# Moving the last FFN's activations and two weight chunks by 32 bytes in SBUF

**Profile.** The page is one execution under the profiler, slowest core; times in us unless marked ns, Lnnn a source line. Parts: engine busy times, 40 slices in busy tenths (PEclk is TensorE's granted clock), DMA queues, the critical chain, the costliest instruction groups (busy, mean ns, idle before and its releaser), DMA issues.

```text
span 1038.3 us, 15900 instructions
## 1 busy us (share of the span) xinstructions
PE 1011.9 (97%) x6476; PEld 905.9 (87%) x6476; DVE 748.1 (72%) x1009; ACT 626.0 (60%) x880; POOL 357.1 (34%) x189
## 2 busy tenths in 40 slices
PE   7999999999998899999999999999999899999997
PEld 7889988888987798888888888888999698888885
DVE  5886999874587789988548666645799687666532
ACT  6776677663467477867427545444679866455531
POOL 1062176630100026665102555510176323554300
PEclk9999999999999999999999999999999899999999
DMA  9533565646341436555553755555342157555441
GB/s 351 216 126 124 225 267 193 207 139 255 130 162 41 143 122 234 212 203 203 185 185 128 255 180 203 189 181 217 128 158 98 58 182 268 171 198 203 129 155 40
DMA packets 27144, 183.45 MB, mean 177 GB/s; under 512 B 3009, under 2 KB 3137, under 8 KB 5825
## 3 DMA queue, kind: packets, MB, share of 16 engines
q1 hardware_dynamic: 26496, 181.40, 49.2%
q10 hardware_dynamic: 576, 1.05, 0.3%
HBM read 181.39 MB, written 1.05 MB: 176 GB/s over the span
## 4 chain that ended last, share of the span: by engine, by line
PE 83%; DVE 10%; ACT 4%; issue 1%; DMA 1%; SPq 0%; DVEq 0%; ACTq 0%
PE psum L329 82%; DVE wlo L1557 3%; ACT whi L1024 1%; DVE Pb L1688 1%; DVE psum L1563 1%; ACT Pb L1158 1%; DVE bias L1563 1%; DVE Y L1563 1%; DMA gain_x<-in_x 1%; DVE Pb L1560 1%; DVE QK L1563 1%; DVE G L1557 0%; DVE Cb L1563 0%; DVE st L1560 0%; DVE QR L1557 0%
## 5 line engine op out<-in xcount | busy, mean ns | idle before, releaser
L329 PE MATMUL psum<-G,whi 128*128 128x512 f32 (+1 forms) x1856 | 550.5, 358 | 7.9 <-DVE wlo L1557 7.9
L1557 DVE TENSOR_TENSOR wlo<-raw,whi 128x2048 fp32r<-128x2048 f32 (+1 forms) x170 | 388.6, 2301 | 178.7 <-ACT whi L1024 178.7
L329 PE MATMUL psum<-G,wlo 128*128 128x256 f32 x1568 | 441.9, 282 | 0.0
L1024 ACT ACTIVATE whi<-raw 128x2048 fp32r<-128x2048 f32 (+1 forms) x170 | 315.9, 1869 | 153.7 <-PE psum L329 138.3
L329 PEld LDWEIGHTS psum<-G,whi 128*128 128x128 f32 x1856 | 329.5, 189 | 61.7 <-DVE G L1563 6.5
L329 PEld LDWEIGHTS psum<-G,wlo 128*128 128x128 f32 x1568 | 296.7, 189 | 0.1
L329 PE MATMUL psum<-A,whi 128*128 128x512 f32 (+1 forms) x784 | 228.6, 354 | 0.0
L2238 POOL TENSOR_TENSOR A<-Ab,A 128x512 fp32r<-128x512 f32 x44 | 141.9, 3225 | 130.6 <-ACT A L1024 130.6
L329 PE MATMUL psum<-A,wlo 128*128 128x256 f32 x656 | 184.7, 282 | 0.0
L329 PEld LDWEIGHTS psum<-A,whi 128*128 128x128 f32 x784 | 138.3, 188 | 20.9
L2238 POOL TENSOR_TENSOR Ab<-Cb 128x512 f32<-128x512 f32 x44 | 113.2, 2573 | 107.0 <-ACT Cb L1067 106.4
(11 more groups left out here) (192 smaller groups left out, 1041.0 us busy)
## 6 DMA issues: line engine op xcount, KB each, us to landing
raw<-in_wst SPq DMA_DIRECT2D x165, 1024.0 KB, 5.0
bias<-in_bias_c SPq DMA_DIRECT2D x1, 2048.0 KB, 9.7
raw<-in_wst SPq DMA_DIRECT2D x3, 512.0 KB, 8.0
raw<-in_wst ACTq DMA_DIRECT2D x4, 256.0 KB, 6.5
out<-bias SPq DMA_DIRECT2D x4, 256.0 KB, 2.1
gain_x<-in_x SPq DMA_DIRECT2D x3, 256.0 KB, 6.7
bias<-in_bias_a SPq DMA_DIRECT2D x1, 512.0 KB, 7.8
bias<-in_invcnt SPq DMA_DIRECT2D x1, 512.0 KB, 8.0
```

The costliest lines, as they stand in the source:

```text
L329: return pe.matmul(o, a, b, start=start, stop=stop, skip_group_check=True)
L1024: return act.activation(o, i, ACT.Copy)
L1557: return dve.tensor_tensor(o, a, b, op)
```

**Starting point.**

| | before |
|---|---|
| time, median of 3 | 1039.95 us |
| time of the profiled execution | 1040.13 us |
| its span in the trace | 1038.3 us |
| TensorE matmuls (PE) busy | 1011.9 us, 97% |
| TensorE weight loads (PEld) busy | 905.9 us, 87% |
| VectorE (DVE) busy | 748.1 us, 72% |
| ScalarE (ACT) busy | 626.0 us, 60% |
| GpSimd (POOL) busy | 357.1 us, 34% |
| matmuls with A stationary (whi,A and wlo,A), mean of one | 396 and 395 ns |
| weight loads from whi, wlo / from wextra, mean of one | 188, 189 / 191 ns |
| chain that ended last: PE, DVE, ACT | 83%, 10%, 4% of the span |

**Task.**

```python
def swiglu_ffn(h, w13, w2):
    gate, up = jnp.split(h @ w13, 2, axis=-1)
    return (jax.nn.silu(gate) * up) @ w2
...
        h = rms_norm_2(x, mix_norm[l])
        proj = h @ w_in[l]
...
        x = x + y @ w_out[l]
        x = x + 0.5 * swiglu_ffn(rms_norm_2(x, ffn2_norm[l]), ffn2_w13[l], ffn2_w2[l])
    return rms_norm_2(x, final_norm)
```

**Modification.** A2 becomes a window of a room that starts where off_64 was. F3 uses a window that starts at the room's beginning, 32 bytes lower; the other FFNs use the place that they had. wextra loses the 32 bytes ahead of it; the mixer's other buffers get a filler (off_M) and stay where they were. In the change's words the F3 activations and wextra then lie at 128 modulo 256 bytes, as whi and wlo do; they lay 32 bytes higher, at 160. No instruction is added or removed.

```diff
-        sb("off_64", [P, 8])
...
-            A2 = sb("A2", [P, FT, 2, S], F32R, reg)
-            Ahi, Alo = A2[:, :, 0, :], A2[:, :, 1, :]
+            A2room = sb("A2room", [P, FT * 2 * S + 8], F32R, reg)
+            A2 = A2room[:, 8:8 + FT * 2 * S].rearrange("p (t a s) -> p t a s", t=FT, a=2)
+            A2last = A2room[:, 0:FT * 2 * S].rearrange("p (t a s) -> p t a s", t=FT, a=2)
+
+            def activations(ph):
+                a = A2last if ph == F3 else A2
+                return a[:, :, 0, :], a[:, :, 1, :]
...
             wextra = sb("wextra", [P, 6144], F32R, reg)
         with ExitStack() as reg:
+            sb("off_M", [P, 8], F32, reg)
             Mhi = sb("Mhi", [P, DT, S], F32R, reg)
...
-                        add_rows(ph, c0 + 22 + j, j, Ahi, Alo, j == 0, j == FP - 1, tiles_ready, out_free, FP, True)
+                        add_rows(ph, c0 + 22 + j, j, *activations(ph), j == 0, j == FP - 1, tiles_ready, out_free, FP, True)
...
-                    copy(Ahi[:, 2 * p:2 * p + 2, :], Ab[:, p % 2, :, :]).then_inc(s_ahi, 1)
+                    copy(activations(ph)[0][:, 2 * p:2 * p + 2, :], Ab[:, p % 2, :, :]).then_inc(s_ahi, 1)
...
-                    TT(Alo[:, 2 * p:2 * p + 2, :], Ab[:, p % 2, :, :], f(Ahi[:, 2 * p:2 * p + 2, :]), ALU.subtract).then_inc(s_alo, 1)
+                    h, l = (a[:, 2 * p:2 * p + 2, :] for a in activations(ph))
+                    TT(l, Ab[:, p % 2, :, :], f(h), ALU.subtract).then_inc(s_alo, 1)
```

**Effect.** Run time stayed within half a per cent, down by 0.21%.

The kernel after takes 1037.43 us (median of 16 runs), the kernel before 1039.85 us (16 runs): a ratio of 0.9979, 95% interval 0.9973 to 0.9986. That is 2.4 us less, 0.2%.

The account below looks back on a forecast made before the run. TensorE was taken to bound both places where the change acts. 0.98 us from the down projection and 0.18 us, partly lost, from the mixer made -1.1 us: 1038.8 us, 0.1% less, range 1036.8 to 1040.3.

Parts of the forecast that it names:

- TensorE bounds both places: Last FFN's down projection and mixer: TensorE sets the time, in the former without a gap, for 53.21 us of the wait chain.
- The new pace of the down projection, 229.6 ns, and the term of 0.98 us: Last FFN's down projection: 264 matmuls each 3.7 ns faster than 233.3 ns through cheaper weight loads, 0.98 us, all on the path.
- The mixer's 72 matmuls, 0.18 us: Mixer, products on wextra: 72 matmuls each 2.5 ns faster, 0.18 us, partly lost since VectorE ends the waits 30 us later.
- The moved writes cost nothing: Last FFN: the moved writes of A by ScalarE and GpSimd run ahead of need and add no time.
- The risk: operands at one residue collide: Last down projection: A and weights both at 128 collide, 8 ns lost on each of 264 matmuls, 1042.0 us; slower, chance 0.07.
- The rival of a clearly faster kernel: the place of A holds up the streaming itself: Last down projection: streaming nears 213.3 ns, 20 ns off each of 264 matmuls, 5.3 us, 1034.7 us; over 0.2% faster, chance 0.17.

**Why the prediction held in its range, and where its reason failed.**

The main cause of the measured gain is the down projection of the last FFN. Its 264 matmuls, 512 columns wide, came every 226.7 ns instead of every 233.3 ns, because the activations (stationary) now lie at the same place modulo 256 bytes as the weights that stream against them. When the place of the activations was stepped by 32 bytes from chunk to chunk, the fast pace came at equal places alone, and it moved along when the weights moved by 32 bytes. That is 264 x 6.6 ns = 1.7 us, and the stage measures it: from its first to its last product with wlo (the low halves of the weights) 62.63 us before, 60.95 us after. With the activations moved alone the kernel took 1038.02 us against 1039.45 us (ratio 0.9985, interval 0.9976 to 0.9994); the whole change took 1037.43 us against 1039.85 us.

- **TensorE bounds both places.** Right for the down projection: the chain of waits lay on TensorE there for 53.21 us before and 51.73 us after, and what each matmul gained came out at the end of the stage. In the mixer it holds for the products on wextra (the two weight chunks with places of their own), up to 763.77 us; from there the chain lay on VectorE, as forecast.
- **The new pace of the down projection, 229.6 ns, and the term of 0.98 us.** This is the step that failed, in size and in reason. The pace came from the up projection, as what a pair of 512 and 256 columns takes less a narrow matmul, with the claim that 128 is a cheap start for a weight load and 160 a dear one. Measured: 226.7 ns and 1.7 us. With the activations put 32 bytes further from chunk to chunk, and the weights at 128, only the chunk at 128 reached 227.1 ns; that at 64 took 229.2 ns, and 0, 32, 96, 160, 192 and 224 took 232.5 to 234.2 ns. With the weights moved to 160 the fast chunk was the one at 160 (227.1 ns), the half fast one that at 96 (229.2 ns), and 128 was slow (232.9 ns). So no start is cheap or dear by itself in this stage; the distance of the two operands decides. In the up projection the moving operand, G, lies 32 bytes from the weights, and another sequence of widths runs there, so its pace says nothing certain for the down projection. That the kernel came out faster all the same was luck: a move to 128 was forecast to help as a better start for a weight load, and it also happened to bring the activations level with the weights.
- **The mixer's 72 matmuls, 0.18 us.** The size was right: on wextra they went from 119.6 to 116.7 ns, 0.2 us in all. It was not lost to the waits on VectorE in the traces: some 40 us behind the last of these products, at 807 us, the trace after was still 0.28 us ahead of the one before, counted from the start of the mixer. Alone in the kernel the move gave a ratio of 1.0002 (0.9993 to 1.0011), in which 0.2 us can't be seen.
- **The moved writes cost nothing.** Right: GpSimd's 44 low halves took 141.9 us before and 141.8 us after, and in chunks 2 to 10 of the down projection the matmuls came every 226.7 ns, with no wait for a write.
- **The risk: operands at one residue collide.** The other way round here: equal places are the best distance in the down projection. The forecast gave a slower kernel a chance of 0.07. The same rule can't be carried to the narrow matmuls of 256 columns: with stationary and streamed operand both at 160 they took 119.6 ns (wextra before) and 120.0 ns (the second attention layer's output with all weights at 160), with the stationary weights at 128 against 160 they took 116.7 to 117.1 ns. With the stationary operand left at 160 and only the streamed weights moved from 128 to 160 they went from 117.9 to 120.0 ns, so there too it is not the stationary operand's place alone, and equal places are the slower ones.
- **The rival of a clearly faster kernel: the place of A holds up the streaming itself.** In kind this was nearer to what happened than the price of a weight load, since the place counted against that of the streamed operand. In size it was not: 6.6 ns a matmul came off where this rival put 20 ns, and 226.7 ns is still 13.4 ns above its 213.3 ns.
- **The time.** 1038.8 us was forecast, in a range of 1036.8 to 1040.3; 1037.43 us was measured. The gain of 2.4 us is twice the forecast 1.1 us, just over 0.2%, where the largest chance (0.76) lay on a smaller change and 0.17 on a gain above 0.2%. Of the missing 1.3 us, the mis-sized pace explains 0.7 us.

Open is what is left of the median, some 0.5 us beyond the 1.7 us and the 0.2 us. It is no larger than what the intervals leave: 1.7 us is in that of the whole change (1.5 to 2.8 us) and in that of the activations alone (0.6 to 2.5 us). The kernel before itself differed by 0.4 us between the two sets of runs (1039.85 and 1039.45 us), and the whole change was not run again beside its parts.

A candidate for the rest is the clock. In the profiled executions the mixer ran at half the clock near 810 us before, and not after, and 0.6 us of the lead came in the 13 us around this stretch. But the stretch was there too with either part alone, and with the mixer's chunks moved alone those 13 us gave 0.4 us of lead in spite of it. With the activations moved alone, the four executions with a mean granted clock of 0.998 took 1037.63 to 1037.76 us, the five at 0.995 took 1038.21 to 1038.45 us, so such a stretch may be worth some 0.6 us. In the kernel after the two don't go together: 12 of 16 show 0.998 and took 1037.18 to 1038.19 us, the other four (0.995 and 0.996) 1037.22 to 1038.35 us. In the kernel before they do so less well (1039.45 and 1039.62 us at 0.999, 1039.09 to 1039.46 us at most of the 0.997). Whether the change makes the slow stretch rarer, and what that is worth, was not settled.

The Trainium skill, page "TensorE: Matmul & The Clock Gate", section "Wait — 56ns, not 53.3ns?", has back-to-back warm matmuls of 512 columns 215.7 ns apart. In this case they are 226.7 ns apart at the best distance and about 233 ns at most others, each with a weight load of its own, so the measured pace is the one to reckon with here. The Trainium skill, page "SBUF — State Buffer", section "A bandwidth-pool intuition that's wrong (but worth ruling out)", states that TensorE has a second, independent read port for weight loads. Here the places of the two operands still count for each other, by 6.6 ns a matmul; by what path was not shown.

**What to carry to other kernels.**

Where TensorE runs without a gap and each matmul has its own weight load, read the distance of the starts at two places of the operands, and take the distance modulo 256 bytes between stationary and streamed operand as something to tune: it was worth 6.6 of 233.3 ns. Tune it in the sequence of widths that runs there, since equal places were best for 512 columns, but the worse of two choices for 256. Placing one operand 32 bytes further from chunk to chunk, with the other left where it is, showed all eight distances in a single trace.

**What was not expected of the hardware.**

- The distance modulo 256 has a second, weaker good value: with A 64 bytes below the weights 229.2 ns, at both places of the weights.
- With the weights at 160, pairs of 512 and 256 columns ran at 353.3 ns in the first two FFNs and then at 346.7 ns in most of the third and the last, with nothing moved between. Both began at the slow pace too and left it some way into the up projection, just behind two products for the norm's sum that break the sequence (569.65 and 865.54 us). So the pace can have two steady values for the same places; whether such a break is what throws it from one to the other was not tried.
- The weight load's own time didn't tell any of this: 188 ns in the median for A, before and after, while the distance of the matmuls went from 233.3 to 226.7 ns.
